# Gathering each expert pair's tokens on the fly, and an expert ring of 12 units in place of 8

## What was changed

The expert ring gets 12 slots. The four new ones lie in `aux` where `gsel` was, in `work` where `gT` was, and in `xn` where the gathered tokens of all experts were; SyncE requests the first 12 units under the waits that the diff shows. `gsel`, `gT` and `xg` are gone. Only the first pair's tokens are gathered ahead of the first product; each pair gathers the next pair's (16 matmuls) between its turned hidden rows and its down product, and VectorE copies them from PSUM. The weighted rows of a pair are made by VectorE when the pair comes up, from a row of token numbers (made once, during the `memo` stage) compared with the pair's choices and multiplied by its gates.

```diff
--- before.py
+++ after.py
@@ -32,7 +32,7 @@
 NE = 16
 CAP = 2 * LAT // NE
 SLOTS = 8
-EXPERT_SLOTS = 8
+EXPERT_SLOTS = 12
 BEHIND = 4
 UNIT = KC * P
 MOD_GROUPS = [(0, 0), (0, 1), (0, 2), (1, 0), (1, 1), (1, 2)]
@@ -241,26 +241,30 @@
         early = [big[:, j * DOUBLE:(j + 1) * DOUBLE] for j in range(6)]
         early += [aux[:, 7168 + j * DOUBLE:7168 + (j + 1) * DOUBLE] for j in range(EARLY - len(early))]
         expert_ring = [ring_all[:, j * DOUBLE:(j + 1) * DOUBLE] for j in range(6)]
-        expert_ring = [halves[:, 0].rearrange("p k t -> p (k t)")] + expert_ring\
-            + [halves[:, 1].rearrange("p k t -> p (k t)")]
+        xn_flat = xn[:, :, :].rearrange("p k t -> p (k t)")
+        expert_ring = [halves[:, 0].rearrange("p k t -> p (k t)"), aux[:, 3072:5120]] + expert_ring\
+            + [work[:, 0:DOUBLE], xn_flat[:, 0:DOUBLE], xn_flat[:, DOUBLE:2 * DOUBLE],
+               halves[:, 1].rearrange("p k t -> p (k t)")]
         assert len(expert_ring) == EXPERT_SLOTS
         experts = {n: t[n].rearrange("(u a) p d -> u (a p d)", a=2).rearrange("u (p x) -> u p x", p=P)
                    for n in ("gate", "up", "down")}
         hs = aux[:, 0:2048].rearrange("p (s d) -> p s d", s=2)
         sel = aux[:, 2048:3072].rearrange("p (s n) -> p s n", s=2)
-        gsel = aux[:, 3072:5120].rearrange("p (s e h n) -> p s e h n", s=2, e=NE, h=2)
         aff = aux[:, 5120:5152].rearrange("p (s e) -> p s e", s=2)
         affT = aux[0:NE, 5152:5408]
         top = aux[0:NE, 5408:5440]
         topi = aux[0:NE, 5440:5472].bitcast(U32)
         topf = aux[0:NE, 5472:5504]
-        spread = aux[0:NE, 5504:6528].rearrange("p (a n) -> p a n", a=2)
+        spread = aux[0:NE, 5504:6016]
+        turned_top = aux[0:NE, 6016:6144].rearrange("p (a h n) -> p a h n", a=2, h=2)
         own = aux[0:NE, 6528:7040]
-        grow = aux[:, 3072:4096]
+        grow = aux[:, 7168:8192]
         otok = aux[:, 0:2048].rearrange("p (q d) -> p q d", q=2)
         xe = aux[:, 11264:11776].rearrange("p (k n) -> p k n", k=KC)
-        xg = xn
-        gT = work[:, 0:2048].rearrange("p (g t) -> p g t", g=NE // 2)
+        token_row = aux[:, 11776:12032]
+        pair_sel = aux[:, 12032:12160].rearrange("p (s n) -> p s n", s=2)
+        choice = aux[:, 12160:12184].rearrange("p (g c) -> p g c", c=3)
+        pair_choice = aux[:, 12184:12187]
         gx = work[:, 2048:2560].rearrange("p (h t) -> p h t", h=2)
         sg, hp = work[:, 2560:3072], work[:, 3072:3584]
         hTe = work[:, 3584:4096].rearrange("p (c n) -> p c n", c=4)
@@ -326,6 +330,11 @@
         s_he = sem("expert_hidden")
         s_xe = sem("expert_tokens")
         s_gx = sem("expert_gates_staged")
+        s_tokd = sem("token_diagonals")
+        s_tokr = sem("token_row_in_psum")
+        s_psel = sem("choices_of_next_pair")
+        s_gath = sem("tokens_of_next_pair")
+        s_pair = sem("choice_of_pair")
         s_hturn = sem("expert_hidden_turned")
         s_hT = sem("expert_hidden_turned_in_sbuf")
         s_ye = sem("expert_out_in_sbuf")
@@ -485,7 +494,13 @@
                         elif n == 0:
                             sp.wait_ge(s_nD, NORM["n2"]["nd"])
                         elif n == 1:
+                            sp.wait_ge(s_osb, JOBS["mla"][3])
+                        elif n == 2:
                             sp.wait_ge(s_used, u0)
+                        elif n == 8:
+                            sp.wait_ge(s_part, NORM["nmoe"]["n"] + 1)
+                        elif n == 9:
+                            sp.wait_ge(s_moe, 2)
                         elif n == EXPERT_SLOTS - 1:
                             sp.wait_ge(s_seed, 1)
                         sp.dma_start(expert_ring[slot], experts[name][i * 8 + (8 * pair + 4 * (j % 2) + j // 2)])\
@@ -539,7 +554,7 @@
 
             pool.wait_ge(s_osb, JOBS["mla"][3])
             pool.dma_start(own, t["own"]).then_inc(s_tab, 16)
-            pool.wait_ge(s_moe, 15)
+            pool.wait_ge(s_scat, 1)
             pool.dma_start(grow, bass.AP(t["final2"].tensor, 0, [[0, P], [1, D]])).then_inc(s_grow, 16)
 
 
@@ -911,7 +926,13 @@
             all_read(st["memq"])
             attention("mem")
             heads_read("mem")
-            rows(st["memo"], lambda k: x2[:, k, :], LAT)
+            def token_numbers(c):
+
+                if c == 2:
+                    pe.wait_ge(s_tokd, 1)
+                    pe.matmul(ps[:, 7, 0:LAT], ones, gx[:, 0, :], start=True, stop=True).then_inc(s_tokr, 1)
+
+            rows(st["memo"], lambda k: x2[:, k, :], LAT, between=token_numbers)
             norm_whole("nmoe")
 
             for k in range(KC):
@@ -945,41 +966,29 @@
                                    ident, start=k % 4 == 0, stop=False, skip_group_check=True)
             mm.then_inc(s_seed, 1)
             pe.wait_ge(s_moeD, 2)
-            for a in range(2):
-                mm = pe.matmul(ps[:, 4 + a, :], ones[0:NE, :], spread[:, a, :], start=True, stop=True)
-            mm.then_inc(s_moe, 1)
+            pe.matmul(ps[:, 5, :], ones[0:NE, :], spread, start=True, stop=True).then_inc(s_moe, 1)
+
+            def gathered(choices):
+
+                for k in range(KC):
+                    for q in range(2):
+                        mm = pe.matmul(ps[:, 6, k * 2 * CAP:(k + 1) * 2 * CAP], hs[:, q, k * P:(k + 1) * P], choices[:, q, :],
+                                       start=q == 0, stop=q == 1)
+                return mm
+
             pe.wait_ge(s_sel, 1)
-
-            for k in range(KC):
-                for q in range(2):
-                    mm = pe.matmul(ps[:, 6 + k // 4, (k % 4) * P:(k % 4 + 1) * P], hs[:, q, k * P:(k + 1) * P],
-                                   sel[:, q, 0:P], start=q == 0, stop=q == 1)
+            gathered(sel[:, :, 0:2 * CAP]).then_inc(s_moe, 1)
+            pe.wait_ge(s_moeD, 3)
+            which = own.rearrange("p (g e n) -> p e n g", e=2, n=CAP)
+            for e in range(2):
+                for a in range(2):
+                    mm = pe.matmul(ps[64 * e:64 * e + 64, 7, 8 * a:8 * a + 8],
+                                   turned_top[:, a, :, :].rearrange("p h n -> p (h n)"), which[:, e, 0, :], start=True,
+                                   stop=True)
             mm.then_inc(s_moe, 1)
             u0 = st["experts"].u0
 
-            def other_tokens(k):
-
-                pe.wait_ge(s_moeA, max(2, 2 + k - 1))
-                for q in range(2):
-                    mm = pe.matmul(ps[:, 6 + k % 2, P:512], hs[:, q, k * P:(k + 1) * P], sel[:, q, P:512],
-                                   start=q == 0, stop=q == 1)
-                mm.then_inc(s_moe, 1)
-
-            def turned_choices(k):
-
-                if k not in (2, 5):
-                    return
-                r = k // 3
-                pe.wait_ge(s_moeA, 2 + KC + r)
-                for g in range(4):
-                    for q in range(2):
-                        o = (g % 2) * LAT + q * P
-                        mm = pe.transpose(
-                            ps[:, 6 + g // 2, o:o + P],
-                            gsel[:, q, 8 * r + 2 * g:8 * r + 2 * g + 2, :, :].rearrange("p e h n -> p (e h n)"), ident)
-                mm.then_inc(s_moe, 1)
-
-            def product(i, base, part, lhs, ahead=False, between=None):
+            def product(i, base, part, lhs, ahead=False):
 
 
                 for kk in range(4):
@@ -1002,29 +1011,23 @@
                                                stop=k == KC - 1)
                             if a and not ahead:
                                 mm.then_inc(s_used, 1)
-                        if between:
-                            between(k)
                 return mm
 
-            def pair_steps(i, pair, base):
+            def pair_steps(i, pair, base, last=False):
 
                 pe.wait_ge(s_xe, i + (pair + 1))
-                if pair == 0:
-                    pe.wait_ge(s_moeD, 3)
-
-                product(i, base, 0, lambda k, e: xe[:, k, e * CAP:(e + 1) * CAP],
-                        between=other_tokens if pair == 0 else None)
-                if pair == 0:
-                    pe.wait_ge(s_moeD, 4)
-                product(i, base, 1, lambda k, e: xe[:, k, e * CAP:(e + 1) * CAP],
-                        between=turned_choices if pair == 0 else None)
-                if pair == 0:
-                    pe.wait_ge(s_moeA, 4 + KC)
+                for part in range(2):
+                    if part and pair == 0:
+                        pe.wait_ge(s_moeD, 4)
+                    product(i, base, part, lambda k, e: xe[:, k, e * CAP:(e + 1) * CAP])
                 pe.wait_ge(s_he, i + (pair + 1))
                 for c in range(4):
                     mm = pe.transpose(ps[:, 6, c * P:(c + 1) * P], hp[:, c * P:(c + 1) * P], ident)
                 mm.then_inc(s_hturn, 1)
                 pe.wait_ge(s_hT, i + (pair + 1))
+                if not last:
+                    pe.wait_ge(s_psel, i + (pair + 1))
```

(65 more changed lines are left out.)

## What the kernel has to compute

```python
def expert_choice_moe(h, w_router, w_gate, w_up, w_down):
    b, s, d = h.shape                                   # 1, 256, 1024
    cap = max(1, CAPACITY_FACTOR * s // N_EXPERTS)      # 32 tokens for each of 16 experts
    aff = jax.nn.softmax((h @ w_router).astype(jnp.float32), axis=-1)
    gates, idx = lax.top_k(jnp.swapaxes(aff, 1, 2), cap)
    xg = jax.vmap(lambda hb, ib: hb[ib])(h, idx)
    a = jax.nn.silu(jnp.einsum("becd,edf->becf", xg, w_gate)) * jnp.einsum("becd,edf->becf", xg, w_up)
    yo = jnp.einsum("becf,efd->becd", a, w_down) * gates[..., None].astype(h.dtype)
    return jax.vmap(lambda ib, vb: jnp.zeros((s, d), vb.dtype).at[ib.reshape(-1)].add(vb.reshape(-1, d)))(idx, yo)
...
        x = x + memory_cross_attention(...)
        x = x + expert_choice_moe(rmsnorm_2(x, norm_moe_g[l]), w_router[l], w_exp_gate[l], w_exp_up[l], w_exp_down[l])
    return rmsnorm_2(x, norm_final_g)
```

## The kernel as it stood

| | |
|---|---|
| time, median of three runs | 2214.83 us (2210.59 to 2216.68) |
| the profiled execution | 2211.71 us, span 2209.9 us |
| TensorE matmul busy | 1976.1 us (89%) |
| VectorE, ScalarE busy | 621.7 us (28%), 291.6 us (13%) |
| moved by DMA | 422.50 MB, mean 191 GB/s |
| chain that ended last | TensorE 76%, DMA 17%, VectorE 5% |

### Profiler output for the unedited kernel

How to read it: one execution, slowest core, us unless ns; L and a number is a source line. 1 busy time by engine, 2 the same in 40 slices (tenths; PEclk the granted TensorE clock), 3 DMA queues, 4 the chain that set the end, 5 groups by cost and what they waited for, 6 DMA issues and landing times.

```text
span 2209.9 us, 20051 instructions
## 1 busy us (share of the span) xinstructions
PE 1976.1 (89%) x7886; PEld 1127.9 (51%) x7886; DVE 621.7 (28%) x1149; ACT 291.6 (13%) x659; POOL 85.2 (4%) x123
## 2 busy tenths in 40 slices
PE   8999999899999999998999999999999876555664
PEld 5444464344444443644688888887888421111111
DVE  6881483354450301003521102125222300000001
ACT  2200280100000000203410000014001200000000
POOL 1110000010002300000000000000000000000000
PEclk9999999999999999999999999999999987888877
DMA  9771202255557211312144543442363699999997
GB/s 350 263 251 48 76 1 79 86 190 168 170 173 204 91 66 50 105 48 77 42 150 150 176 140 128 155 139 93 119 226 132 262 414 422 422 422 422 422 421 297
DMA packets 86005, 422.50 MB, mean 191 GB/s; under 512 B 9841, under 2 KB 9969, under 8 KB 60913
## 3 DMA queue, kind: packets, MB, share of 16 engines
q1 hardware_dynamic: 70416, 364.10, 44.2%
q0 software_dynamic: 15520, 57.45, 8.0%
HBM read 420.47 MB, written 2.95 MB: 192 GB/s over the span
## 4 chain that ended last, share of the span: by engine, by line
PE 76%; DMA 17%; DVE 5%; issue 1%; ACT 1%; SPq 0%; DVEq 0%; ACTq 0%
PE ps L604 55%; DMA hT<-in_up 6%; PE ps L662 5%; DMA hT<-in_down 5%; DMA hT<-in_gate 4%; PE ps L1000 4%; PE ps L720 2%; PE ps L753 2%; PE ps L777 2%; DVE small L1554 1%; PE ps L766 1%; DVE aux L1453 1%; PE ps L679 1%; DMA aux<-in_ada 1%; PE ps L711 1%
## 5 line engine op out<-in xcount | busy, mean ns | idle before, releaser
L604 PE MATMUL ps<-xn,ring 128*128 128x256 f32 (+1 forms) x2432 | 768.5, 478 | 7.0 <-ACT xn L1112 5.7
L604 PEld LDWEIGHTS ps<-xn,ring 128*128 128x128 f32 x2432 | 463.0, 191 | 308.7 <-issue 267.6
L604 PE MATMUL ps<-big,ring 128*128 128x256 f32 (+1 forms) x1088 | 314.6, 452 | 11.3 <-DMA ring<-in_memkv 9.8
L604 PEld LDWEIGHTS ps<-big,ring 128*128 128x128 f32 x1088 | 208.6, 192 | 116.0 <-issue 84.5
L1000 PE MATMUL ps<-ring,aux 128*32 128x512 f32 x768 | 157.8, 746 | 83.2 <-DMA ring<-in_up 29.3
L604 PE MATMUL ps<-aux,ring 128*128 128x257 f32 x704 | 153.4, 381 | 0.0
L604 PEld LDWEIGHTS ps<-aux,ring 128*128 128x128 f32 x704 | 133.8, 190 | 18.9 <-issue 0.4
L1453 DVE SCALAR_TENSOR_TENSOR aux<-aux,scond 128x1024 f32<-128x1024 f32 x112 | 137.4, 1280 | 8.1 <-DMA aux<-in_ada 8.1
L1778 DVE TENSOR_TENSOR work<-work,ps 128x512 f32<-128x512 f32 x8 | 8.3, 1041 | 420.2 <-PE ps L1000 420.2
L1000 PEld LDWEIGHTS ps<-ring,aux 128*32 128x32 f32 x768 | 32.6, 122 | 172.1 <-issue 172.1
L1000 PE MATMUL ps<-ring,work 128*32 128x512 f32 x336 | 76.0, 795 | 41.9 <-DMA ring<-in_down 25.3
(11 more groups left out here) (215 smaller groups left out, 1279.2 us busy)
## 6 DMA issues: line engine op xcount, KB each, us to landing
ring<-in_gate SPq DMA_DIRECT2D x48, 1024.0 KB, 15.1
ring<-in_up SPq DMA_DIRECT2D x48, 1024.0 KB, 15.3
ring<-in_gu SPq DMA_DIRECT2D x88, 512.0 KB, 3.5
ring<-in_down SPq DMA_DIRECT2D x42, 1024.0 KB, 15.5
aux<-in_ada POOLq DMA_DIRECT2D x64, 512.0 KB, 4.4
ring<-in_wqkv SPq DMA_DIRECT2D x48, 512.0 KB, 3.6
ring<-in_down SPq DMA_DIRECT2D x32, 704.0 KB, 4.0
ring<-in_win SPq DMA_DIRECT2D x44, 512.0 KB, 3.5
```

The lines of the kernel that those rows point to most:

```text
L604: mm = pe.matmul(ps[:, bank(s, c), 0:T], ring[:, slot(s.u0, j), k * P:(k + 1) * P], rhs(kk), start=kk == 0, stop=kk == nk - 1)
```

## Timing with the edit

New time over old: 0.9938, so faster.

| | before | changed |
|---|---|---|
| time, median of 6 runs each | 2214.01 us (2210.59 to 2216.68) | 2199.13 us (2197.43 to 2204.68) |
| ratio, 95% interval | | 0.9938 (0.9924 to 0.9952) |
| span of the profiled execution | 2209.9 us | 2196.5 us |
| last weight unit landed | 2192.89 us | 2179.53 us |
| from there to the end of the span | 17.0 us | 17.0 us |

The kernel became 13.7 us faster by the ratio (10.6 to 16.8 us, ratio times 2214). The profiled executions differ by 13.4 us, and all of it lies ahead of the last landing.

The account below looks back on a forecast made before the run. The prediction took the experts to be bound by DMA at 422 GB/s from about 1750 us. Its terms, 9.9 + 2 + 3 = 15 us, gave 2200 us, range 2194 to 2206.

Parts of the forecast that it names:

- four units of 2.485 us: Ahead of the saturated DMA stretch: twelve slots bring four more units into idle DMA time, 4 x 2.485 = 9.9 us off.
- the second term: Start of the experts: shorter broadcast of choices and no gathering between gate steps bring the first release 2 us earlier.
- the third: Saturated stretch: of 7.1 us beyond the units' time, partly latency, partly first-pair pauses, 3 us come back.
- the 17.0 us behind it: After the last unit lands: last down product, scatter, final norm and store, 17 us, stay as they are.
- The strongest way to the other side: Experts' DMA: twelve requests in flight or new unit places lower the rate 4%, costing 17 us, giving about 2217 us.
- The row of token numbers: On TensorE, ahead of the first release: making this row costs about 0.5 us, set against the earlier release.
- Later pairs: Gather in each later pair: some 4 us of TensorE, hidden in its waits for DMA.

## Review

### Why the prediction was right, and where a term was mis-sized

**What the prediction said.** The experts are bound by DMA, so the time falls by what is fetched earlier: four units of 2.485 us in a hole ahead of the saturated stretch (9.9 us), an earlier first release (2 us), and pauses of the first pair that go away (3 us), in sum 15 us and 2200 us. The kernel took 2199.13 us, with a landing 13.4 us earlier: the total came so close partly by luck, since the second term came out 0.8 us too small and the third 2.3 us too large.

**The main cause.** DMA moves 422 GB/s in the saturated stretch before and after the change, the last unit landed 13.4 us earlier, and the 17.0 us behind it stayed. What moved the end is above all what DMA had already brought when its saturated stretch began. With the four extra requests held back until the first unit was used, and nothing else altered, the kernel was 10.0 us slower than the changed one, with an interval of some 4 us either way; 4 x 2.485 us is 9.9. In the trace of that kernel the last landing is 8.9 us later, once the 2.1 us are set aside by which the stages ahead of the experts happened to end later. That term was right in mechanism and, within this interval, in size.

**The DMA rate with 12 requests in flight.** The strongest way to the other side, a rate 4% lower, did not come: 422 GB/s from 2050 to 2100 us with either ring. The Trainium skill, "DMA: Bandwidth & Descriptors", section "Where 436 GB/s comes from", gives 435 GB/s as the ceiling of the 16 SBUF ports that DMA goes through; the trace agrees in that 422 GB/s is a little under it and did not move with the number of requests. The same section of the Trainium skill says that between HBM and SBUF the HBM side binds, at about 358 GB/s; here, with one core at work, weights came from HBM at 422 GB/s, and the measurement decides.

**The earlier first release.** Forecast 2 us; the first request that waits for a used unit came at 1745.63 us instead of 1748.39, 2.8 us earlier. Of this, 1.1 us are the shorter way to the first product, 1743.68 instead of 1744.82 us, and the rest is mostly the gathering that no longer stands between the first gate products. The row of token numbers cost 0.43 us on TensorE, as allowed for. The starts of the first product, before and after (timeline):

```profile
1744.82 0.62 PE L1000 MATMUL ps<-hT,aux 128*32 128x512 f32 x2 [0.69 <-ACT aux L1298]
```

```profile
1743.68 0.62 PE L1009 MATMUL ps<-hT,aux 128*32 128x512 f32 x2 [0.35 <-ACT aux L1301]
```

**The pauses.** This term was mis-sized: forecast 3 us, measured 0.7. Beyond 2.485 us for each unit to come, the stream needed 7.1 us before and 6.5 us after. (The three terms as measured, 9.9 + 2.8 + 0.7 = 13.4 us, make up the 13.4 us of the landing; they must, since the third is what the other two leave.) There was less to win than 3 us: of the 7.1 only 2.2 us were pauses of the first pair, (48 + 47 + 91) x 5 / 422 by these windows of the kernel before, and with seven eighths of the gather inside the first pair left out, where DMA did not pause there at all, 5.1 us were still left.

```profile
1760.00:1765.00 5.00, 5.00 (x28) 1.67 (x24) 0.00 (x0) 1.01 (x3) 0.00 (x0) 1.00 0.97 374
1765.00:1770.00 5.00, 5.00 (x48) 1.92 (x44) 0.00 (x0) 3.19 (x4) 0.00 (x0) 1.00 0.97 375
1790.00:1795.00 5.00, 5.00 (x52) 1.50 (x48) 0.00 (x0) 0.00 (x0) 0.00 (x0) 1.00 0.88 331
```

The pauses from 1760 did go (422 GB/s from 1760 to 1775 us), but the one behind the first pair, 1.1 us from 1790, became one of 1.9 us from 1786. The step that failed is that the first pair would pause less: it stopped for longer. Between its up product and the first used gate unit of the next pair no unit came free for about 26 us (1761.2 to 1787.2), against 16 us before (1775.7 to 1791.7). SyncE's requests on either side of the stop, before and after (timeline):

```profile
1776.39 0.33 SPq L491 DMA_DIRECT2D hT<-in_gate  x1
1791.67 0.33 SPq L491 DMA_DIRECT2D hT<-in_up  x1
```

```profile
1761.24 3.70 SPq L506 DMA_DIRECT2D ring<-in_up  x2
1787.23 3.39 SPq L506 DMA_DIRECT2D ring<-in_up  x4
```

New in that stop is the gather of the next pair's tokens, 7.09 us, and the down product took 9.58 us instead of 7.12. TensorE's granted clock is 0.50 from 1760 to 1775 us, the lower of its two levels, after an up product in which it had been waiting for units (2.45 us of matmuls in the 5 us from 1755). The same gather at full clock, for the first pair, took 3.79 us, and before the change, with the gathering and turning still between the products, the clock stayed at 1.00 from 1760 to 1775 us. Thirty microseconds of units in flight almost covered the stop: DMA fell to 261 GB/s from 1786 to 1791 us, which cost 1.9 us. With seven eighths of this gather left out, the dip was gone (423 GB/s) and the stream was 1.4 us shorter. The Trainium skill, "TensorE: Matmul & The Clock Gate", section "Loop structure matters more than you think", describes such a loop, waiting for DMA between short bursts of matmuls, as one that runs at the low clock; the 0.50 behind the waits here agrees. The down products in the chain, before and after, and the gather at full clock (timeline):

```profile
1778.29 7.12 PE ps L1000 x64
```

```profile
1771.39 9.58 PE ps L1009 x64
```

```profile
1739.21 3.79 PE L975 MATMUL ps<-aux 128*128 128x64 f32 x32 [0.57 <-DVE aux L1761]
```

**What the prediction did not see.** It took the ring's size mainly for a matter of the start, let its depth count only for the 3 us of pauses, and priced a gather in the later pairs (some 4 us) but not what the one in the first pair does to the stop. With the new gather and the old ring of 8 units the kernel took 2221.28 us, 1.0024 times the time before (1.0009 to 1.0040): slower, because the stop without a free unit (23.8 us) outlasts eight units in flight (19.9 us), and DMA fell to 57 GB/s for ten microseconds. That twelve units nearly outlast the longer stop was not worked out beforehand; it was luck. Step by step, by the ratios times 2214 us:

| step | us |
|---|---|
| gather and gates in place, ring of 8 | +5.3 |
| ring of 12, but only 8 units requested before the first use | -9.1 |
| the four extra units requested in the idle time | -10.0 |
| sum | -13.7 |

So the ring is worth 19 us here, half by what it holds at the start and half by outlasting a stop that the gather itself makes longer. Each of these steps has an interval of some 3 to 4 us either way. The -9.1 and the traces agree: behind its first release the stream with 8 units needed 15.9 us beyond its units' time, that with 12 needed 5.4.

The plain comparison, 23.8 us against 19.9, says a loss of 4 us, and DMA lost more than twice that. It fits better to count from the moment when the last unit that was still awaited is in, because from there on DMA has only the ring's units to move. From the first matmul on the last up units to the next request it is 18.0 us before the change, 28.8 in the changed kernel, 28.2 with the ring of 8, and 24.9 with the four requests held back. These matmuls (timeline; each had waited for DMA), in this order, and the next request of the last of the four kernels:

```profile
1773.71 0.62 PE L1000 MATMUL ps<-ring,aux 128*32 128x512 f32 x2 [1.48 <-DMA hT<-in_up]
```

```profile
1758.45 2.78 PE L1009 MATMUL ps<-ring,aux 128*32 128x512 f32 x16 [2.55 <-DMA ring<-in_up]
```

```profile
1780.57 1.07 PE L1001 MATMUL ps<-ring,aux 128*32 128x512 f32 x2 [2.05 <-DMA hT<-in_up]
```

```profile
1770.36 1.92 PE L1010 MATMUL ps<-ring,aux 128*32 128x512 f32 x16 [1.72 <-DMA ring<-in_up]
...
1795.24 0.84 SPq L507 DMA_DIRECT2D ring<-in_up  x2
```

With the ring of 8 the next request is at 1808.74 us. Against eight units in flight (19.9 us) or twelve (29.8 us) that leaves 1.9, 1.0, -8.3 and 4.9 us, and what DMA lost there was some 1, 2, 10 and 0 us: the ring has to outlast this longer stretch, and with 1.9 us to spare DMA still lost 1 us, with 4.9 none.

**Later pairs.** Their gathers do hide, as forecast: the one at 1867.68 us took 6.28 us, and DMA moved 419 to 423 GB/s in each 5 us from 1860 to 1880.

**What stays open.** How much of the stop is the clock and how much the gather was not parted: no kernel was run with the same work at full clock. An estimate from the rows: 7.09 - 3.79 = 3.3 us of the gather and 9.58 - 7.12 = 2.5 us of the down product would be the clock, 3.8 us the gather's work, of some 10 us by which the stop grew. The sums left over for the stream, and their differences of 1 us or so, come from one execution of each kernel, and how much they vary between executions was not read.

### What to carry to other kernels

In a stretch that DMA bounds at its full rate, count two things about a prefetch ring: how many units it can take before the stretch begins, each worth its transfer time as long as DMA would be idle, and whether its units in flight outlast the longest stop in which the consumer frees nothing, counted from the landing of the last unit that the consumer waited for. Work that is put on the consumer to free memory for the ring lengthens that stop, so the two belong together and should be priced together. A gather that looks hidden behind DMA waits is hidden only while units are still in flight.

### What the runs showed of the hardware

Going from 8 to 12 requests of 1 MB in flight, spread over other places of SBUF, left DMA's rate at 422 GB/s. TensorE's waits for DMA are not free for the work behind them: after one of them 32 gather matmuls took 7.09 us at a granted clock of 0.50, against 3.79 us at 1.00.
